# Sparse attention: values of a head pair gathered in one PSUM bank, its split and the norm placed at other steps

## The edit

The four value tiles of a head pair go to the four quarters of one PSUM bank, 6 or 7 by the pair's parity, and `mix_hl` is split straight from that bank; the copy `out_tile` and its tile by tile signals are gone. A new semaphore tells ScalarE that a pair is whole; the low half on VectorE stands at the third step of the next pair, behind the maxima, where it stood at the second. Each head's division by its sum signals by itself. The norm's sums and reciprocal move from step 13 (counted from 0) to step 2; its root and refinement move from steps 13 and 14 to the end of the stage. The spread of the norm moves from ahead of the output product to between its first two accumulators, and `two_products` calls `between` there.

```diff
-NORM_STEP = len(STEPS_2) - 3
+NORM_STEP = 2
...
         # TensorE, two_products (no other call gives `between`)
                 for s in range(2):
+                    if s and between is not None:
+                        between()
                     ws.append(open_slab())
...
-                if between is not None:
-                    between()
...
         # TensorE, dsa
                 def turn_maps(i):
                     j, t = STEPS_2[i]
-                    pe.wait_ge(p_normed, normed.now() + i + 1)
                     if i:
                         pe.wait_ge(t_taken, items.now() + i)
                     for a in range(2):
+                        pe.wait_ge(p_normed, normed.now() + 2 * i + a + 1)
                         for k in range(t + 1):
...
                 def value(i):
-                    pe.wait_ge(o_taken, outs.now() + max(i - 1, 0))
+                    if t == 0 and j < 2:
+                        pe.wait_ge(o_taken, outs.now() - 1 + j)
+                    elif t == 0:
+                        pe.wait_ge(hl_ready, hl.now() + 2 + j - 1)
                     for k in range(t + 1):
                         for a in range(2):
                             h = 2 * j + a
-                            mm = nc.tensor.matmul(ps[HD * a:HD * a + HD, 6 + i % 2, 0:P], ...)
-                    mm.then_inc(o_ready, 1)
+                            mm = nc.tensor.matmul(ps[HD * a:HD * a + HD, 6 + j % 2, t * P:(t + 1) * P], ...)
+                    if longest(i):
+                        mm.then_inc(pair_ready, 1)
...
-                    if i == NORM_STEP + 1:
+                    if STEPS_2[i - 1] == (1, 0):
                         pe.wait_ge(var_ready, norms.now())
...
                     if i == NORM_STEP:
-                        pe.wait_ge(o_taken, outs.now() + i - 1)
+                        pe.wait_ge(o_taken, outs.now())
                         placed["tiles"] = norm_sums([(1, [(0, SEQ)])] * 2, sumG, heads=2)
...
         # TensorE, mixed2
-                norm_spread(0, placed["tiles"], heads=2)
-                pe.wait_ge(o_taken, outs.now())
-                two_products(LAT, act, MIX_ORDER)
+                two_products(LAT, act, MIX_ORDER, lambda: norm_spread(0, placed["tiles"], heads=2))
...
         # ScalarE, dsa
                 def high(j):
-                    act.wait_ge(o_taken, outs.now() + QT * (j + 1))
-                    mix_high(j)
+                    act.wait_ge(pair_ready, HEADS // 2 * l + j + 1)
+                    nc.scalar.activation(mix_hl[j][:, 0, :], ps[:, 6 + j % 2, :], copy).then_inc(hi_ready, 1)
...
-                    if i == NORM_STEP:
-                        roots(2 * 2 * QT)
                     if i and i % QT == 0:
                         high(i // QT - 1)
                 high(n // QT - 1)
+                roots(2 * 2 * QT)
...
         # VectorE, dsa
                     for a in range(2):
                         p = p2[i % 3][:, a, 0:nk]
-                        ins = nc.vector.tensor_scalar(p, p, st[:, 4 + a:5 + a], None, ALU.mult)
-                    ins.then_inc(p_normed, 1)
+                        nc.vector.tensor_scalar(p, p, st[:, 4 + a:5 + a], None, ALU.mult).then_inc(p_normed, 1)
-                def out_tile(i):
-                    j, t = STEPS_2[i]
-                    dve.wait_ge(o_ready, outs.now() + i + 1)
-                    nc.vector.tensor_copy(mix[:, j, t * P:(t + 1) * P], ps[:, 6 + i % 2, 0:P]).then_inc(o_taken, 1)
+                def rest(j):
+                    low(ps[:, 6 + j % 2, :], (mix_hl[j][:, 0, :], mix_hl[j][:, 1, :]))
...
                     normalise(i)
                     if i + 2 < n:
                         maxima(i + 2)
-                    if i:
-                        out_tile(i - 1)
-                        if i % QT == 1 and i > 1:
-                            mix_low(i // QT - 1)
+                    if i > QT and i % QT == 2:
+                        rest(i // QT - 1)
                     if i == NORM_STEP:
                         add_squares(segs, sumG, None)
                         reciprocal_of(segs, heads=2)
-                    elif i == NORM_STEP + 1:
-                        refined_roots(segs, heads=2)
-                out_tile(n - 1)
-                mix_low(n // QT - 1)
+                rest(n // QT - 1)
+                refined_roots(segs, heads=2)
```

More of the change, by code:

```diff
@@ L607, in build @@
         p_normed = sem("p_normed")
+        pair_ready = sem("pair_ready")
         t_ready = sem("t_ready")
@@ L1509, in value @@
                             h = 2 * j + a
-                            mm = nc.tensor.matmul(ps[HD * a:HD * a + HD, 6 + i % 2, 0:P], va[:, k, h * HD:(h + 1) * HD],
-                                                  pT2[i % 2][:, a, k * P:(k + 1) * P], start=k == 0, stop=k == t)
-                    mm.then_inc(o_ready, 1)
+                            mm = nc.tensor.matmul(ps[HD * a:HD * a + HD, 6 + j % 2, t * P:(t + 1) * P],
+                                                  va[:, k, h * HD:(h + 1) * HD], pT2[i % 2][:, a, k * P:(k + 1) * P],
+                                                  start=k == 0, stop=k == t)
+                    if longest(i):
+                        mm.then_inc(pair_ready, 1)
                 scores(0)
@@ L1531, in dsa @@
                 items.add(n)
-                normed.add(n)
+                normed.add(2 * n)
                 exped.add(2 * n)
-                outs.add(n)
                 maps.add(2 * n)
             def mixed2(l):
-                norm_spread(0, placed["tiles"], heads=2)
-                pe.wait_ge(o_taken, outs.now())
                 act = lambda k, g: (mix_hl[k][:, 0, :], mix_hl[k][:, 1, :])
-                two_products(LAT, act, MIX_ORDER)
+                two_products(LAT, act, MIX_ORDER, lambda: norm_spread(0, placed["tiles"], heads=2))
                 for _ in range(2, DC):
```

## What the kernel has to compute

```python
def hybrid_layer(x, ...):
    h = rms_norm_2(x, norm1_g)
    (qa, ka, va, qi, ki, wi, qb, kb, vb, rb, gl, uc) = split_cols(h @ w_in)
    ...
    o_a = dsa_attention(qa, ka, va, qi, ki, wi)          # 8 heads of 64; top 128 keys, causal
    ...
    o_b = gla_chunked(qb, kb, vb, log_a)                 # linear attention, 4 heads of 64
    o_b = rms_norm_2(o_b, gla_norm_g)
    o_b = o_b * silu(rb)
    o_c = multiscale_pool(uc, w_pool, pool_scale)
    x = x + concatenate([o_a, o_b, o_c]) @ w_out
    return x + conv_glu_ffn(rms_norm_2(x, norm2_g), ...)

# in dsa_attention, for the selected keys:
    s = einsum('bqhd,bqkhd->bhqk', qb, kg) * ATTN_SCALE
    p = softmax(where(valid, s, -inf))
    o = einsum('bhqk,bqkhd->bqhd', p, vg)
```

## Where the time went without the edit

| what | value |
| --- | --- |
| median of three runs | 3450.44 us (3448.45 to 3452.46) |
| profiled execution, its own time | 3455.19 us |
| span of its profile | 3453.1 us |
| mean granted TensorE clock | 0.988 |
| TensorE products busy | 3359.1 us, 97% |
| VectorE busy | 2090.2 us, 61% |
| ScalarE busy | 1318.3 us, 38% |
| GpSimd busy | 123.0 us, 4% |
| stage `dsa`, layer 1, window 2357.60 to 2413.00 us | TensorE 47.45, VectorE 36.58, ScalarE 36.71 us busy; clock 0.90 |
| window 2972.00 to 3040.00 us, layer 2, with what stands just ahead | TensorE 60.51, VectorE 42.10, ScalarE 39.76 us busy; clock 0.87 |

### Its profile

How to read it: one execution, slowest core, us unless ns; L and a number is a source line. 1 busy time by engine, 2 the same in 40 slices (tenths; PEclk the granted TensorE clock), 3 DMA queues, 4 the chain that set the end, 5 groups by cost and what they waited for, 6 DMA issues and landing times.

```text
span 3453.1 us, 45755 instructions
## 1 busy us (share of the span) xinstructions
PE 3359.1 (97%) x18104; PEld 2710.8 (79%) x18104; DVE 2090.2 (61%) x3304; ACT 1318.3 (38%) x2084; POOL 123.0 (4%) x70
## 2 busy tenths in 40 slices
PE   7999999999999999999999999998999999999998
PEld 5866778888888887767787888776888887688887
DVE  5856563465576755545547775596566549756643
ACT  4454443333213323544444333445322234532322
POOL 0000000000000000000000000150000006000000
PEclk9999999999999999999999999999999999999999
DMA  6411112212262232101132333320233332123333
GB/s 267 147 44 44 50 47 76 61 57 65 103 233 96 81 115 68 43 19 48 51 97 86 97 97 107 93 91 25 86 97 97 105 104 82 44 68 96 94 102 98
DMA packets 79220, 300.54 MB, mean 87 GB/s; under 512 B 8784, under 2 KB 8912, under 8 KB 77904
## 3 DMA queue, kind: packets, MB, share of 16 engines
q1 hardware_dynamic: 77760, 291.47, 26.4%
q10 hardware_dynamic: 1296, 6.82, 0.5%
HBM read 296.16 MB, written 2.10 MB: 86 GB/s over the span
## 4 chain that ended last, share of the span: by engine, by line
PE 89%; DVE 6%; ACT 2%; issue 1%; DMA 1%; POOL 0%; SPq 0%; DVEq 0%; ACTq 0%
PE ps L758 25%; PE ps L759 24%; PE ps L760 24%; PE ps L1080 2%; PE ps L1122 2%; PE ps L1146 1%; PE ps L1160 1%; PE ps L1167 1%; PE ps L1137 1%; DVE work L2950 1%; PE ps L776 1%; DVE top L2949 1%; PE ps L1023 1%; PE ps L1025 1%; PE ps L1024 1%
## 5 line engine op out<-in xcount | busy, mean ns | idle before, releaser
L2206 DVE TENSOR_TENSOR split<-raw,split 128x1024 fp32r<-128x1024 f32 x406 | 496.9, 1224 | 764.7 <-ACT split L1600 763.9
L1600 ACT ACTIVATE split<-raw 128x1024 fp32r<-128x1024 f32 x436 | 460.4, 1056 | 731.6 <-PE ps L760 660.9
L758 PE MATMUL ps<-h,split 128*128 128x512 f32 x1320 | 521.7, 395 | 0.0
L760 PE MATMUL ps<-h,split 128*128 128x512 f32 x1320 | 514.1, 389 | 0.0
L759 PE MATMUL ps<-h,split 128*128 128x512 f32 x1320 | 513.9, 389 | 0.0
L758 PE MATMUL ps<-h_hl,split 128*128 128x512 f32 (+1 forms) x752 | 283.4, 377 | 11.2 <-DVE h_hl L2286 8.0
L758 PEld LDWEIGHTS ps<-h,split 128*128 128x128 f32 x1320 | 247.8, 188 | 58.0 <-issue 6.4
L759 PEld LDWEIGHTS ps<-h,split 128*128 128x128 f32 x1320 | 247.9, 188 | 54.0 <-issue 3.6
L760 PEld LDWEIGHTS ps<-h,split 128*128 128x128 f32 x1320 | 247.8, 188 | 51.8
L759 PE MATMUL ps<-h_hl,split 128*128 128x512 f32 (+1 forms) x752 | 265.3, 353 | 0.0
L760 PE MATMUL ps<-h_hl,split 128*128 128x512 f32 (+1 forms) x752 | 265.2, 353 | 0.0
(11 more groups left out here) (443 smaller groups left out, 6335.9 us busy)
## 6 DMA issues: line engine op xcount, KB each, us to landing
raw<-wstream SPq DMA_DIRECT2D x442, 512.0 KB, 3.5
ada_t<-ada_w SPq DMA_DIRECT2D x80, 512.0 KB, 4.6
first_w<-ada_first SPq DMA_DIRECT2D x4, 2048.0 KB, 25.0
x<-x_in SPq DMA_DIRECT2D x1, 3072.0 KB, 12.8
x<-x_in ACTq DMA_DIRECT2D x1, 3072.0 KB, 11.5
ada_c<-c_in SPq DMA_DIRECT2D x2, 1024.0 KB, 5.2
out<-x SPq DMA_DIRECT2D x8, 256.0 KB, 2.0
par<-params SPq DMA_DIRECT2D x1, 1345.0 KB, 6.0
```

What stands on the lines that cost most here:

```text
L758: nc.tensor.matmul(o, wh, a[0], start=first, stop=False)
L760: return nc.tensor.matmul(o, wl, a[0], start=False, stop=last)
L1600: nc.scalar.activation(split_of(n)[:, 0, :], raw[:, n % RAW_SLOTS, :], copy).then_inc(hi_split, 1)
L2206: nc.vector.tensor_tensor(split_of(n)[:, 1, :], raw[:, n % RAW_SLOTS, :], split_of(n)[:, 0, :].bitcast(F32), ALU.subtract).then_inc(split_ ...
```

## Timing with the edit

Change in run time: -0.28%.

The changed kernel took 3443.18 us (median of 9 runs, 3436.59 to 3447.68) against 3450.79 us (9 runs) before, 7.6 us between the medians. The ratio on record is 0.9972, 95% interval 0.9963 to 0.9981, which is 6.6 to 12.8 us; the quotient of the two medians, 0.9978, lies within it. The profiled execution took 3443.07 us; its span is 3441.2 us, the mean granted clock 0.992.

What follows compares the result with a forecast made beforehand. No engine saturated: a TensorE-ScalarE ring, closed by VectorE once per head pair, sets the end. Per layer 2.4 + 1.88 - 1.6 + 1.5 + 1.3 = 5.5; two layers 11 us, less 1: 3440.5 us, range 3435 to 3446.5.

Steps and rivals of the forecast that it cites:

- The ring: Second-block head pairs: copy gone, low half later, first head earlier; 0.8 us a pair, three pairs, 2.4 us a layer.
- The norm's sums: End of stage to step three: 1.88 us leave the chain, 1.6 come back where TensorE has little slack.
- Table load and root: End of stage: load of 1.28 us and root of 0.21 go behind the last pair, covered by output products.
- The clock in the last pair: End of stage, clock at 0.55 and 0.59: 2.3 us lost, 1.3 expected back without the pause.
- The sum: Per layer 2.4 + 1.88 - 1.6 + 1.5 + 1.3 = 5.5 us; two layers 11, less 1: 3440.5 us.
- 1 for the spread: Output products: 1 us taken off the two layers' gain for the norm's later spread between them.
- The other way round: Last pair and step-three sums: clock falls, twice 2.3 us lost per layer, VectorE gain hidden, 3453 us; chance slower 0.05.

## Looking back

### Why the prediction was right in its direction and where its sum was off

The forecast was a gain of 10 us, to 3440.5 us; the medians gained 7.6 us.

The main cause of the measured gain is that VectorE no longer closes the ring of a head pair, the loop in which TensorE's transposes, ScalarE's copies of them and TensorE's value products wait for one another. The second and the third pair took 10.38 us before and 9.55 us after, in every layer; with the norm left at its old steps and only the attention's parts changed they also took 9.55, and the kernel then took 3448.05 us against 3452.18. The second part of the gain is the last pair, 14.1 us before and 9.54 after, less 2.9 us that the first pair lost. It comes only with both parts: with the norm moved alone the last pair still took 12.81 us at a fallen clock, the fall ran on into the output product, and the kernel took 3455.08 us against 3452.18. The attention's parts alone thus gave 4.1 us (interval 0.0 to 7.9) and the norm's move alone lost 2.9 (a loss of 6.2 to a gain of 0.3), neither clear of no change, while the whole gained 7.6 (and 9.3 in a repetition).

Apart from the clock the norm's move gave little. With the norm at its old steps and the attention's parts changed, the layer whose clock held took 88.10 us from the linear attention's values to the end of the output product, against 88.62 with the whole change, whose clock falls behind the sums: 3.05 us less in the last pair stand against 3.25 more in the first and 0.33 more in the output product. A layer with the norm moved and no fall at all, with one joint signal for both heads, took 87.58. The other layer of that execution, whose clock fell in the last pair, took 91.10. What the move was seen to bring is in the main a last pair without such a fall.

Point by point:

- **The ring.** The forecast was that TensorE and ScalarE would close the ring at about 0.8 us less a pair. That was right: 0.83. Put back by itself in the changed kernel, the low half's old place costs a pair 0.37 us (9.92) and a joint signal of both heads 0.1 (9.65), where the forecast had let each head's signal count for half of 0.76. The missing copies (0.20 each) were not put back by themselves, and as each part was tried with the others in place the shares need not add up to 0.83. The forecast counted three pairs; before the change the last pair was closed by the norm, not by VectorE, so the ring gave 0.83 only twice per layer and 0.35 in the first pair, 2.0 us a layer where 2.4 stood; the last pair's 4.6 us are put to the norm and the clock below.
- **The norm's sums, the term that was mis-sized.** The forecast let 1.6 of their 1.88 us come back at the third step, where the change puts them. With the sums taken from there the first pair took 10.88 us and with them 14.13: 3.25 us came back, the full 1.88 and 1.37 of a fall of the clock right behind them. Less 0.35 that the first pair gained by the ring's parts, the net loss there was 2.9 us per layer.
- **Table load and root.** The forecast that they are covered by the output products was right; the chain of waits after the change has neither. With the norm in the last pair at full clock that pair took 12.59 us, without it 9.54, so leaving sums, load and root out of it was worth 3.05 us there; the separate rows add up to 1.88 + 1.28 + 0.21 = 3.37.
- **The clock in the last pair.** The forecast took 2.3 us as lost, from busy time and clock, and 1.3 as coming back. Against the last pair at full clock with the norm still in it, which ran with the attention's parts changed, the loss was 14.14 - 12.59 = 1.55 us: 0.67 on value products and 0.87 on transposes. The transposes slowed before those (six in 1.54 us instead of 0.87) ran beside ScalarE's exponentials and table load. In the last pair all of it came back; the fall behind the sums took 1.37 in the first.
- **The sum.** The terms for one layer were 5.5 us, the chain of waits gives 3.0 in layer 1: first pair +2.9, two pairs -1.68, last pair -4.6, output product with the spread +0.36. Two layers make 5.9 us where 10 were forecast: 11, less 1 for the spread, which cost 0.7. The medians gained 7.6 us in one comparison (interval 6.6 to 12.8) and 9.3 in the other (4.8 to 11.0), where the repetition's own stretch gave 5.7. So 1.7 and 3.6 us are not located in that stretch, and it is in part luck that the time came so near the forecast. The same difference between a kernel's gain and that of its profiled stretch runs from -1.3 us (low half at its old step) to 5.3 us (sums behind the last pair) in the four other variants and the norm's move alone, so it may be no more than the spread between executions. The runs differ in how long TensorE stood at the lower clock: the mean granted clock was 0.9911 over 55 runs of the kernel before and 0.9923 over 20 of the change. Among runs of one mean clock the change is 4.3 us (0.992: medians 3447.3 and 3443.1) to 6.3 us (0.991: 3452.2 and 3446.0) faster; at 0.990, 0.993 and 0.994, with fewer runs, 5.0 to 7.8 us. Why the clock fell less over the whole run, and whether the kernel before falls more often in the linear attention than the change by its own order, stays open; falls there were seen in four of sixteen layers, with the same order of work.
- **The other way round.** The danger named was a clock that falls in the last pair, without scores to fill the gaps, and around the sums. Behind the sums it fell in eight of the ten layers that had them in the third or fourth step, and at that place in none of the six that had not. In the last pair it did not fall in any of the eight layers with the new ring and the norm moved (the change twice, the signals joined, the low half put back), at 7.90 us busy of 10.60. It fell there in five of the six layers that had the old ring, the norm at its old steps or both, and in one of the two layers with the new ring and the sums right behind the last pair. Which property of the work decides is not settled: the pair of 9.92 us, which VectorE closed, held its clock too.

With the norm put back, a fall of the clock of some 10 us in one layer (0.50 over 9 us, 0.90 over the next 4) cost 3.0 us to the end of the output product, 91.10 us against 88.10 in the other layer of the same execution. The Trainium skill, "TensorE: Matmul & The Clock Gate", section "Terms", puts the penalty of throttled time at that time times one less the clock's share, here half. By that rule some 10 us of throttled time would cost 5 us, an estimate; the measured cost was less. ScalarE's copies and table load, during which TensorE waits at either clock, lay in that stretch.

### What to carry to other kernels

Ask of each short instruction on an engine that is only half busy whether it stands ahead of the one that releases the bottleneck; moving 0.6 us of it one step on, dropping a copy of 0.2 us and signalling each head by itself gave 0.83 us per round here, until the next engine closed the ring. Do not price moved work at its own duration alone: 1.88 us of tiny products cost 3.25 at the new place with the clock's fall behind them. And try the parts together as well as alone: here neither part alone gained clear of noise, and the whole did.

### What was not expected of the hardware

- The norm's sums, sixteen recorded matmuls with outputs of 128x2, take 1.88 us, and TensorE's clock is at the lower level shortly after them in eight of the ten layers that have them in the first pair: 1.55 us for twelve recorded value products and 1.82 for eight transposes, against 0.88 and 1.04. Why it falls there was not settled.
- The same order of work in the linear attention ran at a clock of 0.69 in one execution (windows 2965 to 2987) and 1.00 in another, which with a fall in layer 1 made 7.2 us between the two spans. A single pair of spans would have told of 11.9 us for a change whose own stretch gave 5.9.
- The table load took 1.28 us and the root began 0.01 us later. The Trainium skill, "ScalarE: Activation LUTs", section "What ACT_TABLE_LOAD costs", adds a drain of about 1.38 us to a load of about 1.283 us. The load agrees; no such drain is seen in these rows.
